# Reordering the first stages of a transformer trunk kernel: constants, small loads, softplus and scans

## The diff under test

GpSimd no longer waits for the first chunk and no longer issues the nine small loads (LRU gate blocks, expert biases, a norm gain); SyncE issues them, four ahead of chunk 3 and five ahead of chunk 6. ScalarE loads the square root's table before it waits for x and makes the first rounded copy ahead of the turned norm. On VectorE the whole softplus is moved behind the first four convolutions and the memory's norm; ScalarE's part of it moves from chunk 0 to chunk 7. ScalarE's Tanh moves ahead of one rounded copy. After the third, fifth and seventh of the eight scans VectorE does one of the first three SSD convolutions. The diff, with unchanged lines of the moved softplus block left out:

```diff
--- before.py
+++ after.py
+            def early_loads(c):
+
+
+                if c == 3:
+                    sp_.wait_ge(consts_made, 5)
+                    for w, src in enumerate((lru_wa, lru_wx)):
+                        blocks = src[0].rearrange("(j b) i o -> b i j o", b=2)
+                        for b in range(2):
+                            sp_.dma_start(bd[64 * b:64 * b + 64, w, :, 64 * b:64 * b + 64], blocks[b])\
+                                .then_inc(gates_landed, 16)
+                if c == 6:
+                    for q in range(4):
+                        half = q // 2
+                        sp_.dma_start(bias_raw[32 * q:32 * (q + 1), :], b_gate_up[0][:, half * D:(half + 1) * D])\
+                            .then_inc(raw_landed, 16)
+                    sp_.dma_start(gain_moe[:, :].rearrange("p (c k) -> p c k", k=2),
+                                  norm_moe[0].rearrange("(c p k) -> p c k", k=2, p=P)).then_inc(raw_landed, 16)
+
             for c in range(8):
+                early_loads(c)
                 if c >= DENSE_RING:
                     staged(c)
                 if c == 5:
@@ -451,20 +470,6 @@
-            pool.wait_ge(ring_landed[0], 16)
-
-            for w, src in enumerate((lru_wa, lru_wx)):
-                blocks = src[0].rearrange("(j b) i o -> b i j o", b=2)
-                for b in range(2):
-                    pool.dma_start(bd[64 * b:64 * b + 64, w, :, 64 * b:64 * b + 64], blocks[b]).then_inc(gates_landed, 16)
-
-            for q in range(4):
-                half = q // 2
-                pool.dma_start(bias_raw[32 * q:32 * (q + 1), :], b_gate_up[0][:, half * D:(half + 1) * D])\
-                    .then_inc(raw_landed, 16)
-            pool.dma_start(gain_moe[:, :].rearrange("p (c k) -> p c k", k=2),
-                           norm_moe[0].rearrange("(c p k) -> p c k", k=2, p=P)).then_inc(raw_landed, 16)
-
...
             pool.memset(half_mask[:, :], 0.0).then_inc(hot_filled, 1)
             pool.memset(hot[:, :], 0.0).then_inc(hot_filled, 1)
...
             def norm(n):
-                preload(ACT.Sqrt)
                 norm_squares(n)
                 norm_scale(n)
...
             act.wait_ge(consts_made, 5)
+            preload(ACT.Sqrt)
             act.wait_ge(x_landed, 16)
             norm(0)
+            make_hi(1)
             act.wait_ge(misc_freed["dve"], 1)
             norm_turned(0)
             make_hi(2)
...
             for c in range(4):
                 conv_begin(c, xr, 2 * c, LCW, 8, LCB)
-
-                if c == 0:
+            act.wait_ge(mem_landed, 16)
+            norm_squares(1)
+            for c in range(4, 8):
+                if c == 5:
+                    norm_scale(1)
+                if c == 7:
                     act.wait_ge(sp_step, 1)
                     act.activation(sp[:, 2, :], sp[:, 1, :], ACT.Exp).then_inc(sp_act, 1)
                     act.activation(expA[:, :], heads_bc[:, 1, :], ACT.Exp).then_inc(sp_act, 1)
                     act.wait_ge(sp_step, 2)
                     act.activation(sp[:, 4, :], sp[:, 3, :], ACT.Ln).then_inc(sp_act, 1)
-            act.wait_ge(mem_landed, 16)
-            norm_squares(1)
-            for c in range(4, 8):
-                if c == 5:
-                    norm_scale(1)
                 j = 2 * (c - 4)
                 leave(c, gg[:, j:j + 2, :], ACT.Gelu_apprx_tanh, wide_freed)
             norm_turned(1)
...
             make_hi(2 * 8 + 5)
             act.wait_ge(rate_applied, 1)
             act.activation(ab, rb, ACT.Exp)
+            act.activation(rb, rb, ACT.Tanh).then_inc(decay_made, 1)
             make_hi(2 * 8 + 6)
-            act.activation(rb, rb, ACT.Tanh).then_inc(decay_made, 1)
             for c in range(8, 12):
                 if c == 9:
                     preload(ACT.Sqrt)
@@ -660,7 +665,7 @@
...
                 if c == 16:
-                    act.wait_ge(scanned, 1)
+                    act.wait_ge(scanned, KT)
                 conv_begin(c, xbc, 2 * (c - 12), SCW, 16, SCB)
...
+            preload(ACT.Sqrt)
             norm(2)
...
+            preload(ACT.Sqrt)
             norm(3)
...
             wait_misc_filled(dve, "dtT")
             freed(dve.tensor_copy(dtT[:, :], misc_bank("dtT")[0:HEADS, 0:S]))
-            dve.wait_ge(heads_landed, 64)
-            wait_misc_filled(dve, "dt")
-            step(dve.tensor_scalar(sp[:, 0, 32:40], par[:, LAM:LAM + KT], -1.0, None, ALU.mult))
-            for t in range(T):
-                last = dve.tensor_tensor(sp[:, 0, t * HEADS:(t + 1) * HEADS], misc_bank("dt")[:, t * HEADS:(t + 1) * HEADS],
-                                         heads_bc[:, 0, :], ALU.add)
-            freed(last)
-            dve.wait_ge(misc_freed["dve"], frees("dve", "dt"))
-            dve.scalar_tensor_tensor(out=sp[:, 1, :], in0=sp[:, 0, :], scalar=-1.0, in1=sp[:, 0, :], op0=ALU.mult,
-                                     op1=ALU.min).then_inc(sp_step, 1)
-            dve.wait_ge(sp_act, 1)
-            dve.tensor_scalar(sp[:, 3, :], sp[:, 2, :], 1.0, None, ALU.add).then_inc(sp_step, 1)
-            dve.wait_ge(sp_step, 2)
-
...
-            dve.wait_ge(sp_act, 3)
-            step(dve.tensor_tensor(sp[:, 7, :], sp[:, 7, :], sp[:, 4, :], ALU.mult))
...
-            dve.tensor_scalar(lru_rate[:, :], sp[:, 5, 32:40], -RG_C, None, ALU.mult).then_inc(rate_made, 1)
...
-            last.then_inc(dtA_made, 1)
-
...
             def convolve(n, dst, j, taps, tap_step):
...
                 convolve(n, xr, 2 * n, LCW, 8)
             dve.wait_ge(mem_landed, 16)
             norm(1)
+
+            dve.wait_ge(heads_landed, 64)
+            wait_misc_filled(dve, "dt")
+            step(dve.tensor_scalar(sp[:, 0, 32:40], par[:, LAM:LAM + KT], -1.0, None, ALU.mult))
+            for t in range(T):
+                last = dve.tensor_tensor(sp[:, 0, t * HEADS:(t + 1) * HEADS], misc_bank("dt")[:, t * HEADS:(t + 1) * HEADS],
+                                         heads_bc[:, 0, :], ALU.add)
+            freed(last)
+            dve.wait_ge(misc_freed["dve"], frees("dve", "dt"))
+            dve.scalar_tensor_tensor(out=sp[:, 1, :], in0=sp[:, 0, :], scalar=-1.0, in1=sp[:, 0, :], op0=ALU.mult,
+                                     op1=ALU.min).then_inc(sp_step, 1)
+            dve.wait_ge(sp_act, 1)
+            dve.tensor_scalar(sp[:, 3, :], sp[:, 2, :], 1.0, None, ALU.add).then_inc(sp_step, 1)
+            dve.wait_ge(sp_step, 2)
+
...
+            dve.wait_ge(sp_act, 3)
+            step(dve.tensor_tensor(sp[:, 7, :], sp[:, 7, :], sp[:, 4, :], ALU.mult))
...
+            dve.tensor_scalar(lru_rate[:, :], sp[:, 5, 32:40], -RG_C, None, ALU.mult).then_inc(rate_made, 1)
...
+            last.then_inc(dtA_made, 1)
+
...
             wait_misc_filled(dve, "cumsum")
...
             for j in range(KT):
-                last = dve.tensor_tensor_scan(rb[:, j, :], ab[:, j, :], ib[:, j, :], 0.0, ALU.mult, ALU.add)
-            last.then_inc(scanned, 1)
-            dve.wait_ge(scanned, 1)
+                dve.tensor_tensor_scan(rb[:, j, :], ab[:, j, :], ib[:, j, :], 0.0, ALU.mult, ALU.add)\
+                    .then_inc(scanned, 1)
+                if j in (2, 4, 6):
+                    convolve(4 + j // 2 - 1, xbc, 2 * (j // 2 - 1), SCW, 16)
+            dve.wait_ge(scanned, KT)
             dve.tensor_tensor(gg, gg, rb, ALU.mult).then_inc(lru_out, 1)
 
-            for n in range(8):
+            for n in range(3, 8):
                 convolve(4 + n, xbc, 2 * n, SCW, 16)
```

More of the change, by code:

```diff
@@ L1340, in _, with convolve @@
             freed(dve.tensor_copy(dtT[:, :], misc_bank("dtT")[0:HEADS, 0:S]))
+            def convolve(n, dst, j, taps, tap_step):
+                src = wide[:, n % WIDE, :].rearrange("p (j s) -> p j s", j=2)
+                dve.wait_ge(conv_begun, n + 1)
+                for tap in range(3):
+                    if tap:
+                        dve.wait_ge(tap_done, n * 2 + tap)
+                    late = 3 - tap
+                    for b in range(2):
+                        o = dst[:, j + b, late:S]
+                        col = taps + tap * tap_step + j + b
+                        last = dve.scalar_tensor_tensor(out=o, in0=src[:, b, 0:S - late], scalar=par[:, col:col + 1],
+                                                        in1=o, op0=ALU.mult, op1=ALU.add)
+                    last.then_inc(convolved if tap == 2 else tap_done, 1)
+            for n in range(4):
+                convolve(n, xr, 2 * n, LCW, 8)
+            dve.wait_ge(mem_landed, 16)
+            norm(1)
             dve.wait_ge(heads_landed, 64)
@@ L1375, in _ @@
                 step(dve.tensor_copy(d_col[64 * b:64 * b + 64, :], pairs[64 * b:64 * b + 64, b, :]))
[L1378 to L1397, removed]
             wait_misc_filled(dve, "cumsum")
```

## What the kernel has to compute

```python
def hybrid_mixer(hn, w_in, ...):
    proj = hn @ w_in                                   # 1024 -> 5136 columns
    z, xbc, dt_raw, xr, gr = ...                       # column ranges of proj
    xbc = silu(causal_dwconv(xbc, ssd_conv_w, ssd_conv_b))        # 4 taps, 2048 columns
    dt = softplus(dt_raw + ssd_dt_bias)                # 16 heads
    a = -exp(ssd_a_log)
    y = ssd_chunked(xs, dt, a, bm, cm) + xs * ssd_d    # needs cumsum(dt * a)
    y_ssd = gated_rmsnorm(y, z, ssd_norm)
    xr = causal_dwconv(xr, lru_conv_w, lru_conv_b)     # 4 taps, 1024 columns
    hl = rg_lru(xr, lru_wa, lru_ba, lru_wx, lru_bx, lru_lambda)
    y_lru = hl * gelu(gr)
    return concatenate([y_ssd, y_lru], -1) @ w_out

def rg_lru(xr, wa, ba, wx, bx, lam):
    r, i = sigmoid(xr @ blockdiag(wa) + ba), sigmoid(xr @ blockdiag(wx) + bx)
    a = exp(-8 * r * softplus(-lam))
    u = xr * i * sqrt(1 - a * a)
    # scan along the tokens: h[t] = a[t] * h[t-1] + u[t]
```

## Where the time went without the edit

| what | value |
|---|---|
| median of 3 runs | 1311.41 us (1309.85 to 1312.04) |
| the profiled execution's own time | 1312.38 us |
| its span in the trace | 1310.5 us |
| TensorE (PE) matmuls busy | 1190.2 us (91%) |
| VectorE (DVE), ScalarE (ACT), GpSimd (POOL) busy | 351.8, 252.0, 233.5 us |
| TensorE busy in 0 to 50, 50 to 100, 100 to 150 us | 33.82, 44.76, 43.67 us |
| TensorE busy in 150 to 200, 200 to 250 us | 49.24, 48.86 us |
| granted TensorE clock in 0 to 50, 50 to 100, 100 to 150 us | 0.93 of full speed in each |
| share of DMA engines busy in 50 to 100 and 450 to 500 us | 0.37 and 1.00 |
| chain of work that ended last | PE 52%, DMA 22%, issue 11%, POOL 9% |

### Its profile

The page is one execution under the profiler, slowest core; times in us unless marked ns, Lnnn a source line. Parts: engine busy times, 40 slices in busy tenths (PEclk is TensorE's granted clock), DMA queues, the critical chain, the costliest instruction groups (busy, mean ns, idle before and its releaser), DMA issues.

```text
span 1310.5 us, 15575 instructions
## 1 busy us (share of the span) xinstructions
PE 1190.2 (91%) x6158; PEld 646.5 (49%) x6158; DVE 351.8 (27%) x696; ACT 252.0 (19%) x391; POOL 233.5 (18%) x126
## 2 busy tenths in 40 slices
PE   5899899989989999999998989898988989898987
PEld 4899898779754343443434334242424334242423
DVE  2747765723322121121101112111101112111102
ACT  4577454545400000000000000000000000000002
POOL 7558756675400000000000000000000000000000
PEclk8899899999979999999999999999999999999999
DMA  7435533455869999999999999999999999999995
GB/s 218 148 123 161 161 130 129 141 181 193 313 280 399 417 427 413 428 426 429 424 426 427 425 428 424 431 424 427 425 427 427 425 429 423 429 425 429 425 425 236
DMA packets 78035, 454.48 MB, mean 347 GB/s; under 512 B 6704, under 2 KB 35568, under 8 KB 45232
## 3 DMA queue, kind: packets, MB, share of 16 engines
q1 hardware_dynamic: 75568, 451.00, 84.4%
q0 software_dynamic: 688, 1.86, 0.6%
q10 hardware_dynamic: 1744, 1.14, 0.3%
HBM read 452.92 MB, written 1.05 MB: 346 GB/s over the span
## 4 chain that ended last, share of the span: by engine, by line
PE 52%; DMA 22%; issue 11%; POOL 9%; DVE 3%; ACT 1%; SPq 0%; POOLq 0%; DVEq 0%
DMA ring<-in_w_gate_up_dram 21%; PE misc L1172 20%; PE misc L1226 17%; POOL w_lo L485 9%; PE misc L1144 5%; PE wide L883 2%; PE wide L861 2%; PE wide L1151 1%; PE wide L890 1%; PE misc L1160 1%; DVE scratch L1644 1%; DVE scratch L1660 1%; ACT scratch L798 1%; PE misc L1189 1%; DMA ring<-in_w_in_dram 0%
## 5 line engine op out<-in xcount | busy, mean ns | idle before, releaser
L1172 PE MATMUL misc<-ring,scratch 128*64 128x512 f32 x1984 | 446.6, 599 | 36.5 <-DMA ring<-in_w_gate_up_dram 35.6
L1172 PEld LDWEIGHTS misc<-ring,scratch 128*64 128x64 f32 x1984 | 134.9, 137 | 331.0 <-issue 253.0
L485 POOL TENSOR_TENSOR w_lo<-ring,w_hi 128x1024 fp32r<-128x1024 f32 x88 | 219.9, 2519 | 108.9 <-ACT w_hi L576 108.7
L1226 PE MATMUL misc<-ring,scratch 128*64 128x512 f32 x1024 | 223.3, 593 | 13.6 <-ACT scratch L798 13.6
L1643 DVE TENSOR_SCALAR scratch<-misc 128x512 f32<-128x512 f32 x32 | 22.1, 691 | 519.4 <-PE misc L1172 519.4
L1226 PEld LDWEIGHTS misc<-ring,scratch 128*64 128x64 f32 x1024 | 84.5, 137 | 141.3 <-issue 139.5
L576 ACT ACTIVATE w_hi<-ring 128x1024 fp32r<-128x1024 f32 x88 | 92.4, 1055 | 88.0 <-PE wide L861 60.2
L861 PE MATMUL wide<-aT_hi,w_hi 128*128 128x256 f32 x384 | 81.4, 295 | 11.2 <-ACT w_hi L576 6.2
L1144 PE MATMUL misc<-scratch,xn 128*128 128x128 f32 x544 | 71.1, 291 | 11.3 <-DVE scratch L1644 9.0
L861 PE MATMUL wide<-aT_lo,w_hi 128*128 128x256 f32 x384 | 80.2, 292 | 0.0
L1144 PEld LDWEIGHTS misc<-scratch,xn 128*128 128x128 f32 x544 | 68.0, 203 | 15.1 <-issue 13.6
(11 more groups left out here) (275 smaller groups left out, 968.0 us busy)
## 6 DMA issues: line engine op xcount, KB each, us to landing
ring<-in_w_gate_up_dram SPq DMA_DIRECT2D x124, 2048.0 KB, 22.5
ring<-in_w_down_dram SPq DMA_DIRECT2D x128, 1024.0 KB, 24.7
ring<-in_w_in_dram SPq DMA_DIRECT2D x20, 1024.0 KB, 5.2
ring<-in_w_kv_dram SPq DMA_DIRECT2D x8, 1024.0 KB, 5.2
ring<-in_w_out_dram SPq DMA_DIRECT2D x8, 1024.0 KB, 5.0
ring<-in_w_q_dram SPq DMA_DIRECT2D x4, 1024.0 KB, 4.9
ring<-in_w_o_dram SPq DMA_DIRECT2D x4, 1024.0 KB, 5.0
xbc<-in_w_gate_up_dram SPq DMA_DIRECT2D x2, 2048.0 KB, 12.4
```

Source lines behind the costliest of these rows:

```text
L485: pool.tensor_tensor(w_lo[:, n % UNITS, :, :], slot_view(slot)[:, KH * half:KH * (half + 1), :], w_hi[:, n % UNITS, :, :], ALU.subtract).t ...
L1172: last = pe.matmul(ps[SLOTS * half:SLOTS * (half + 1), n * BANK:(n + 1) * BANK], xsel[:, k, SLOTS * b:SLOTS * (b + 1)], weights(p, chunk)[ ...
L1226: last = pe.matmul(pair_ps[0][SLOTS * b:SLOTS * (b + 1), n * BANK:(n + 1) * BANK], actT[:, b, f % 4, SLOTS * (f // 4):SLOTS * (f // 4 + 1) ...
```

## Expected

The prediction took the kernel to be bound by TensorE where the change acts, and summed start, softplus and scans: 1311.4 - 4 - 1.5 - 4.5 = 1301.4 us. It forecast 1301 us, range 1293 to 1309 us.

## Timing with the edit

New time over old: 0.9926, so faster.

The kernel after takes 1301.67 us (median of 4 runs, 1298.77 to 1303.73) against 1311.72 us before (4 runs, 1309.85 to 1312.04): a ratio of 0.9926, 95% interval 0.9911 to 0.9941, or 10.05 us. The profiled execution of after took 1301.33 us, with a span of 1299.4 us; that is 11.1 us less than the span before. The profiled execution of before, 1312.38 us, was slightly slower than its four runs, so differences between the two traces come out about a microsecond larger than the difference of the medians.

The account below looks back on a forecast made before the run.

Parts of the forecast that it names:

- The start, put at 4 us: Before the first product: earlier first remainder ends TensorE's 3.46 us idle, chain behind loses perhaps another microsecond; gain 4 us.
- the microsecond that was counted: At the start: the chain behind TensorE's 3.46 us wait was to lose perhaps another microsecond.
- The softplus, put at +1.5 us net: At the first convolutions: TensorE's 4.6 us wait goes, a new one of about 3 us comes; net gain 1.5 us.
- the new wait: At the cumulative sum: TensorE was to wait about 3 us for the softplus, which ends just before it.
- The scans, put at 4.5 us: At the eight scans: alternation removes most of ScalarE's 10.0 us wait and TensorE's 4.2 us one; gain 4.5 us.
- The way to the end: Expert stage: it and its loads start earlier, the 35.6 us wait for weights moves along, the whole sum reaches the end.
- The other side that was named: Late softplus stalls TensorE some 8 us, small loads on SyncE delay weight chunks as much: 1317 us; slower 0.08.

## Afterwards

### Why the prediction was right in its sum, and where a step missed

**The cause.** The gain of 10.05 us comes from two parts. One is the start: with the wait for the first chunk and the nine small loads off GpSimd, its first subtraction starts at 12.72 instead of 19.94 us; putting both back alone cost 6.7 us, and the changes of the start alone, in the kernel before, gave 4.2 us (2.6 to 5.8). The other is the alternation of scans and convolutions, which alone gave 5.1 us (3.1 to 7.1). Together that is 9.3 us, and the kernel with all but the softplus's move gained 9.6 us. This third part gave nothing that can be measured: with it undone the ratio to before was 0.9927, with it 0.9926.

**The start, put at 4 us.** Freed of its wait and its loads, GpSimd was to make the first remainder earlier. The mechanism held: the first remainder was ready at 15.07 us (forecast 15.5), and TensorE's wait of 3.46 us for it went. Two details missed. ScalarE's norm copies were to start half a microsecond later, at TensorE's cost; they started 0.24 us later (12.54 against 12.30 us), yet TensorE's first product came 1.54 us sooner. In the kernel before it had waited 1.97 us for the rounded copy, made behind the norm copies by 16.5 us; now this copy is ready at 12.64 us and the product waits only for VectorE's part of the norm. And the chain behind the wait lost more than the microsecond that was counted: from the first remainder product to the first dt product it took 6.65 us at half clock (1.2 instead of 2.4 GHz), against 3.84 us in the kernel with only the start changed, 2.8 us more. By the traces the start gave 6.15 us, by the run with it alone 4.2 us. Why the run shows less stays open; single traces differ by 1.7 us here, by whether the first pass runs at half speed, as in the profiled execution after, or at full speed, as in that of the kernel with only the start changed.

GpSimd spent 5.7 us on issuing the nine loads (1.57, 1.36, 1.98 and 0.82 us in the run that put them back), behind a wait of 6.8 us for the first chunk. The Trainium skill, "DMA: Bandwidth & Descriptors", section "SWDGE vs HWDGE vs iDMA", says that for a load issued from GpSimd a program on its cores computes the descriptors, while for SyncE and ScalarE hardware does. The traces do not show the hardware's way to be shorter: SyncE's rows for the same nine loads after the change take 10.0 us (4.75, 2.83, 2.01 and 0.44 us). They cost nothing there because SyncE, done with the first four at 15.90 us, could issue its next chunk only when the first chunk's remainder was made, at 18.96 us.

**The softplus, put at +1.5 us net: the step that failed.** The softplus's move was to end TensorE's wait of 4.6 us at the first convolution, and did, against a new wait estimated at 3 us at the cumulative sum. The old wait was worth 7.04 us, 4.56 us idle and 2.48 us of half clock; the new one was 6.84 us, and with the half clock behind it, less a wait of 1.06 us for the memory's norm that went, TensorE lost 7.86 us there. The net by the traces is -0.8 us, and by the runs nothing. So the failed term is the new wait, put at 3 us and measured at 6.84 us. The 3 us were given without working; they are about what the rows below give if GpSimd had not held VectorE's small instructions up. ScalarE's timeline of after: the exponential's table load follows the last rounded copy at 64.75 us, the logarithm comes at 68.56 us, after 0.87 us for VectorE:

```profile
63.67 1.06 ACT L580 ACTIVATE w_hi<-ring 128x1024 fp32r<-128x1024 f32 x1 [0.91 <-PE wide L868]
64.75 1.28 ACT L631 ACT_TABLE_LOAD   x1
...
68.56 0.24 ACT L634 ACTIVATE sp<-sp 128x40 f32<-128x40 f32 x1 [0.87 <-DVE sp L1380]
```

VectorE's: two instructions of 40 columns take 2.21 and 2.31 us instead of 0.2 us, so that dtA is ready only at 73.2 us. The last seven, which had cost 9.5 us ahead of the convolutions, take 0.8 us here.

```profile
66.31 2.21 DVE L1380 TENSOR_SCALAR sp<-sp 128x40 f32<-128x40 f32 x1 [8.58 <-ACT sp L631]
...
69.91 2.31 DVE L1389 TENSOR_TENSOR sp<-sp 128x40 f32<-128x40 f32 x1
...
72.72 0.17 DVE L1393 TENSOR_SCALAR lru_rate<-sp 128x8 f32<-128x8 f32 x1
...
73.04 0.17 DVE L1397 SCALAR_TENSOR_TENSOR dtA<-sp,expA 128x16 f32<-128x16 f32 x1
```

GpSimd's subtractions in that time: the two long instructions end at 68.52 and 72.22 us, with the subtractions that end at 68.49 and 72.16 us; the seven short ones fall in GpSimd's pause until 89 us.

```profile
61.41 7.08 POOL L490 TENSOR_TENSOR w_lo<-ring,w_hi 128x1024 fp32r<-128x1024 f32 x3 [0.44 <-ACT w_hi L580]
69.82 2.34 POOL L490 TENSOR_TENSOR w_lo<-ring,w_hi 128x1024 fp32r<-128x1024 f32 x1 [1.33 <-ACT w_hi L580]
89.00 6.43 POOL L490 TENSOR_TENSOR w_lo<-ring,w_hi 128x1024 fp32r<-128x1024 f32 x2 [16.84 <-ACT w_hi L580]
```

Undisturbed, the instructions between the two would have run beside the logarithm's table load (66.40 to 67.68 us); by the spacing of the short rows dtA would have come some 3.8 us sooner (an estimate), and the new wait would have been about the 3 us that were forecast. The Trainium skill, "SBUF — State Buffer", section "Who interferes with whom", states the rule: one of VectorE's two pairs of ports to SBUF is also GpSimd's, and an instruction of VectorE contends with one of GpSimd's that reads SBUF if two of its inputs lie in SBUF. In a mode of VectorE that uses both pairs, the same section of the Trainium skill adds, the one that issues first keeps the shared pair for its whole instruction and the other is blocked. The trace agrees: 2.38 us against 0.17 us for the same instruction on 16 columns with two inputs in SBUF, by whether GpSimd subtracts. No run stopped GpSimd's subtractions; that they are the reason rests on these coincidences of start and end.

That this tail was the old wait, and the late start the new one, a run shows: with ScalarE's part and the first thirteen instructions ahead of the convolutions and only the last seven behind the memory's norm, both waits went and the kernel took 1294.14 us, ratio 0.9866 (0.9848 to 0.9885). From the kernel with the whole softplus put back (ratio 0.9927) it differs by the place of these seven alone. So the move in the change had 7 to 8 us in it and spent them again.

**The scans, put at 4.5 us.** Convolutions between the scans were to end ScalarE's long wait, and so TensorE's for a rounded copy. The mechanism held, the size was low. ScalarE's wait of 10.0 us for the convolution behind all scans went, leaving waits of 2.2 us, and TensorE's 4.19 us for the rounded copy went, together with 2.24 us of half clock: 6.43 us by the traces. Alone the alternation gave 5.1 us (3.1 to 7.1).

**A loss that was not forecast.** In chunks 8 to 11 the traces show 0.65 us lost, and it goes with ScalarE's Tanh, moved ahead of one rounded copy. The kernels with the Tanh in its old place (before, the start alone, the scans alone) show two waits of TensorE for a remainder there, 2.1 us in all; the four with it moved show three, 2.8 us. In these four one of GpSimd's subtractions begins while VectorE is in an instruction on 2048 columns (from 96.92 to 99.21 us after the change) and takes 3.62 us instead of 2.41 us:

```profile
97.86 3.62 POOL L490 TENSOR_TENSOR w_lo<-ring,w_hi 128x1024 fp32r<-128x1024 f32 x1 [2.42 <-ACT w_hi L580]
```

No run moved the Tanh alone.

**The way to the end.** The forecast that the gain reaches the end held: 11.11 us by chunk 16, 11.1 us at the end of the span, and the experts' wait for weights 35.9 us against 35.6 us. The other side that was named, small loads on SyncE's queue delaying weight chunks, did not come: in the dense stage after, TensorE waits for no weight load, and ScalarE for one, 1.9 us, the first chunk, which is issued ahead of the small loads.

So the sum, 1301.4 against 1301.67 us measured, was met because the softplus, put too high by 1.5 us (by the runs; 2.3 us by the traces), was offset by terms put too low: start and scans gave 0.2 and 0.6 us more than forecast by the runs with each alone, and some 2 us more each by the traces, which show the half clock that was mostly left out. The mechanisms of start and scans held; that the sum came within 0.3 us is luck.

### What to carry to other kernels

Before moving a chain of small instructions, look at which of them are slow, and why: seven instructions of 0.8 us took 9.5 us beside GpSimd, and moving these alone was worth 7 to 8 us where moving the whole chain was worth nothing. An engine whose results others need at once, as GpSimd's first remainder here, should not wait for a load or issue loads ahead of them (6.7 us here). When summing waits of TensorE, add the half clock behind each that the granted clock shows; here a wait of 4.2 to 4.6 us cost another 2.2 to 2.5 us.

### What the runs showed of the hardware that was not expected

VectorE's instructions on 8 to 40 columns with all inputs in SBUF took 2.2 to 2.4 us when one of GpSimd's subtractions (128 by 1024, 2.4 us) had just begun, and 0.16 to 0.4 us when none was running. It goes the other way too: a subtraction that began while VectorE was in an instruction on 2048 columns took 3.62 us. The convolutions' steps, with an input in PSUM, took as long beside GpSimd as without it: 0.44 us each before, where it mostly rested (10.46 us for 24), and 0.45 us each in after, at 119 us, while it subtracted without a pause (2.68 us for 6).
